# A hybrid decoder step on one core: order of scores, turns and sample steps in its two attention stages

## The chip, the cores and the metric

One Trainium2 chip, one of its cores. The metric is the device time of one execution in microseconds (us). The engines are TensorE (PE; its weight loads are shown as PEld), VectorE (DVE), ScalarE (ACT), GpSimd (POOL) and SyncE (SP, which starts most transfers).

## What is computed

Two layers over 1024 prompt tokens and 32 sample tokens (8 sequences of 4), model width 1024, all in float32. The reference, cut to what matters:

```
for i in range(2):
    mk, mv = memory_kv(mem)                   # 256 memory tokens, 4 heads of 64
    z = rms_norm(x) @ w_in                    # layer 0: q (12 heads), k, v (4 heads), xq; layer 1: u, v, xq
    if i == 0: o = sliding_window_attention(q, k, v, alibi, sinks)   # window 128, blocks of 128 queries
    else:      o = u * (tril(w_s) @ rms_norm(gelu(v)) + b_s)         # chunks of 128
    xo = softmax(xq @ mk.T) @ mv
    x = x + concat([o, xo]) @ w_out
    x = x + (silu(causal_conv3(h @ w_g)) * (h @ w_u)) @ w_down       # d_ff 2816
```

The sample group does the same against its own caches (128 window keys and 256 memory keys for each sequence).

## The kernel before, in words

Everything but the attention stages is long streams of products. A float32 product is made of three matmuls of rounded halves (`products`, L634 to L636: high by high, high by low, low by high) of 128x128 by 352 columns. A `chunk` is 8 such products (24 matmuls) into one of 3 column ranges, a `unit` is 3 chunks. POOL cuts the low halves of the weights (L486), ACT the high ones (L1222), SP streams `raw`.

**Attention** (`prompt_attention(l)`, one function on each engine, in the same order on all). Layer 0 has M = 32 pairs: 8 of memory attention ("mem"), then 24 of window attention ("swa"); layer 1 has M = 8, all mem. A pair is two items n = 2it and 2it+1, each one query block of 128 by two heads. For one item: `scores(n)` on PE (L982, into PSUM bank 2(n%2) and the next), `top(n)` on DVE (the maximum; for swa it also adds the bias, L1976, for mem L1986), `exps(n)` on ACT (L1437), `scale(n)` on DVE (the reciprocal, L1990), `normalise(n)` on POOL (L570), `turn(n)` on PE (16 small transposes for a pair, L1008), `take(n)` on ACT (copies the turned weights into `p_t`, L1222), `values(n)` on PE (L1027), `out(p)` on DVE (L1996). The loops are staggered: iteration `it` scores pair `it` and turns and multiplies pair `it - 2`. `take` of an even item waits for both turns of the pair; `values` of an even item waits for that take and for `out` of the pair before. The first pair of every window head, b = 0, has no keys ahead of its first block: its scores are shorter, and two iterations later it turns 12 tiles and not 16.

On PE an iteration is, before: for `it` 3 to 9 turn, turn, scores(2it), scores(2it+1); for `it` from 10 scores(2it), turn, turn, scores(2it+1). Then follow one sample step, if the table has one, and the two values (in layer 1 the sample step stands after the values).

**Sample steps.** The sample group's attention is cut into steps that are put into the iterations by the tables `PE_STEPS`, `ACT_STEPS`, `DVE_STEPS`, `POOL_STEPS`, which count from `SAMPLE_AT[layer]`. On PE these are window scores (L815 with `s_k`), memory scores (`s_mk`), turns of the sample's weights (L854, L859, L868), window values (one matmul of the new keys, L873, and 8 of the cache, L815 with `s_v`), memory values (`s_mv`) and the turning back of the outputs (L899 to L910). ACT copies each of them out, DVE places the outputs in `z` ("outputs").

**Lead-in.** Before the loop come the first pairs, together with the last normalisation sets (`z_set`, `z_norm`), the turning of v into `v_tok` (`turn_values`, `take_values`) and of the sample's rows. POOL makes the bias tables (L561) and clears `q_pad` and `sp_pad` between its normalisations. In layer 1 the gating (`gate`) stands ahead of the loop.

**Lead-out.** The attention's outputs are cut into halves: `cut(e)` on ACT (`h_hi`, L1222), `low(e)` on DVE (`h_lo`, L2004), e = 8c + position in `CUT_ORDER`. In layer 0 tiles 6 and 7 (memory heads) come first. PE does the first `AHEAD` tiles of chunk 0 of the out-projection inside the loop (`first_outputs`), the rest in `unit(..., cut=l)`, which waits for each tile's `o_done`.

## Time and profile before

| | us |
|---|---|
| median of 3 runs | 2238.39 (2238.03 to 2239.85) |
| the profiled execution, its own time | 2238.22 |
| its span in the trace | 2236.3 |
| PE busy | 2216.7 (99%) |
| DVE, ACT, POOL busy | 1174.1, 664.5, 553.2 |

The page's busy times say which engine bounds the whole. What the change is worth is read in the two attention stages, from about 196 to 310 us and from about 1351 to 1386 us. In a timeline a row stands for the instructions of one kind that follow each other: its start, its length, engine, line, names and count, and in brackets the idle time before it with what ended it. Matmuls are pipelined, so the time that a group takes on PE is from its start to the start of the next row, not its printed length.

### The profile page before, as it was taken

The page shows a single profiled execution, that of the slowest core. Times are in us where ns is not written, and L with a number is a line of the kernel's source. Part 1 is how long each engine was busy: PE and PEld are TensorE (multiplying, and loading weights), DVE is VectorE, ACT ScalarE, POOL GpSimd, SP SyncE. Part 2 cuts the span into 40 slices and gives each one's busy share as a digit, 9 for nine tenths or more (in the row PEclk, how much of TensorE's full clock was granted, in tenths as well). Part 3 has the DMA queues.
Part 4 walks back from the last instruction along what each step waited for, and adds up shares of the span by engine and source line. Part 5 has one row for each costly group of instructions (what it writes and reads, how often), then busy time and mean ns, then how long its engine had stood idle before and what let it go on. Part 6 is the DMA issues. An engine that isn't in the chain of part 4 may idle for free.

```text
span 2236.3 us, 39236 instructions
## 1 busy us (share of the span) xinstructions
PE 2216.7 (99%) x15320; PEld 2142.0 (96%) x15320; DVE 1174.1 (53%) x2164; ACT 664.5 (30%) x1208; POOL 553.2 (25%) x422
## 2 busy tenths in 40 slices
PE   9999999999999999999999999999999999999999
PEld 8997689999999999999999997999999999999999
DVE  8355761745545455444575256165545455454554
ACT  6314962512221122221253226142221122221121
POOL 0004634312221122221252223332221122221221
PEclk9999999999999999999999999999999999999999
DMA  5223001111111011110111130111111111110112
GB/s 189 82 97 141 13 18 43 57 39 47 56 56 34 32 47 56 56 38 29 49 49 61 47 109 18 47 38 57 57 49 37 37 47 56 56 38 28 47 57 91
DMA packets 39305, 123.43 MB, mean 55 GB/s; under 512 B 5328, under 2 KB 13488, under 8 KB 38416
## 3 DMA queue, kind: packets, MB, share of 16 engines
q1 hardware_dynamic: 36384, 113.25, 15.3%
q10 hardware_dynamic: 2832, 8.94, 1.1%
q8 instruction: 62, 1.02, 0.2%
q14 instruction: 27, 0.22, 0.0%
HBM read 115.57 MB, written 8.63 MB: 56 GB/s over the span
## 4 chain that ended last, share of the span: by engine, by line
PE 93%; DVE 3%; ACT 2%; issue 1%; POOL 1%; DMA 0%; SPq 0%; DVEq 0%; ACTq 0%; POOLq 0%
PE ps L634 29%; PE ps L635 29%; PE ps L636 29%; DVE h_lo L1743 2%; ACT s_exp L1437 1%; PE ps L982 1%; PE ps L1027 1%; PE ps L1008 1%; PE ps L815 1%; PE ps L951 1%; ACT p_t L1222 0%; PE ps L803 0%; PE ps L770 0%; DMA x<-in_x_t 0%; PE ps L954 0%
## 5 line engine op out<-in xcount | busy, mean ns | idle before, releaser
L634 PE MATMUL ps<-h_hi,w_hi 128*128 128x352 f32 x3120 | 1013.3, 325 | 4.6 <-DVE h_lo L1743 4.4
L635 PE MATMUL ps<-h_lo,w_hi 128*128 128x352 f32 x3120 | 1000.9, 321 | 0.0
L636 PE MATMUL ps<-h_hi,w_lo 128*128 128x352 f32 x3120 | 1000.4, 321 | 0.0
L486 POOL TENSOR_TENSOR w_lo<-raw,w_hi 128x1024 fp32r<-128x1024 f32 x118 | 298.5, 2530 | 1497.0 <-ACT w_hi L1222 1497.0
L634 PEld LDWEIGHTS ps<-h_hi,w_hi 128*128 128x128 f32 x3120 | 585.8, 188 | 17.2 <-issue 6.2
L635 PEld LDWEIGHTS ps<-h_lo,w_hi 128*128 128x128 f32 x3120 | 586.9, 188 | 0.7
L636 PEld LDWEIGHTS ps<-h_hi,w_lo 128*128 128x128 f32 x3120 | 585.4, 188 | 0.0
L2160 DVE TENSOR_TENSOR x<-x,ps 128x352 f32<-128x352 f32 x528 | 270.8, 520 | 170.5 <-PE ps L636 169.8
L634 PE MATMUL ps<-g_hi,d_hi 128*128 128x352 f32 x1056 | 340.2, 322 | 0.0
L635 PE MATMUL ps<-g_lo,d_hi 128*128 128x352 f32 x1056 | 339.9, 322 | 0.0
L636 PE MATMUL ps<-g_hi,d_lo 128*128 128x352 f32 x1056 | 339.7, 322 | 0.0
L1222 ACT ACTIVATE w_hi<-raw 128x1024 fp32r<-128x1024 f32 (+1 forms) x140 | 145.4, 1040 | 399.4 <-PE ps L636 380.6
L636 PEld LDWEIGHTS ps<-g_hi,d_lo 128*128 128x128 f32 x1056 | 198.7, 188 | 0.0
L635 PEld LDWEIGHTS ps<-g_lo,d_hi 128*128 128x128 f32 x1056 | 198.4, 188 | 0.0
L634 PEld LDWEIGHTS ps<-g_hi,d_hi 128*128 128x128 f32 x1056 | 198.3, 188 | 0.0
L1222 ACT ACTIVATE g_hi<-g_f 128x352 fp32r<-128x352 f32 x132 | 64.2, 498 | 443.5 <-DVE g_f L2147 443.5
L2133 DVE TENSOR_TENSOR a_buf<-ps,rb 128x352 f32<-128x352 f32 x88 | 46.0, 524 | 209.3 <-PE ps L636 209.2
L2086 DVE SCALAR_TENSOR_TENSOR c_buf<-a_buf,conv_c,c_buf 128x1024 f32<-128x1024 f32 x88 | 152.5, 1733 | 2.8
L2147 DVE TENSOR_TENSOR g_f<-c_buf,ps 128x352 f32<-128x352 f32 x132 | 66.5, 519 | 165.5 <-PE ps L636 163.3
L1524 ACT ACTIVATE c_buf<-c_buf 128x1056 f32<-128x1056 f32 x44 | 47.5, 1079 | 264.0 <-DVE c_buf L2089 264.0
L486 POOL TENSOR_TENSOR d_lo<-raw,d_hi 128x1024 fp32r<-128x1024 f32 x44 | 106.4, 2417 | 67.4 <-ACT d_hi L1222 67.4
L1515 ACT ACTIVATE c_buf<-a_buf,conv_c 128x1024 f32<-128x1024 f32 x44 | 54.5, 1238 | 224.8 <-DVE a_buf L2133 224.8
(204 smaller groups left out, 1691.6 us busy)
## 6 DMA issues: line engine op xcount, KB each, us to landing
raw<-in_w SPq DMA_DIRECT2D x181, 512.0 KB, 3.7
s_mk<-in_s_mk SPq DMA_DIRECT2D x2, 2048.0 KB, 9.6
s_mv<-in_s_mv SPq DMA_DIRECT2D x2, 2048.0 KB, 14.4
out_y<-x ACTq DMA_DIRECT2D x7, 528.0 KB
x<-in_x_t SPq DMA_DIRECT2D x2, 1408.0 KB, 11.8
mem_x<-in_mem_t SPq DMA_DIRECT2D x1, 1024.0 KB, 9.0
s_k<-in_s_k SPq DMA_DIRECT2D x2, 512.0 KB, 5.0
s_v<-in_s_v SPq DMA_DIRECT2D x1, 1024.0 KB, 16.2
```

The costliest lines, as they stand in the source:

```text
L486: pool.tensor_tensor(lo, raw[:, slot], hi.bitcast(F32), ALU.subtract).then_inc(prepped, 1)
L634: pe.matmul(out, a, hi_x(k), start=(first and n == 0), stop=False)
L635: pe.matmul(out, a, lo_x(k), start=False, stop=False)
L636: ins = pe.matmul(out, b, hi_x(k), start=False, stop=(last and n == len(ks) - 1))
L1222: return act.activation(out, in_, ACT.Copy)
L1515: act.activation(c_buf[:, s, TS:T], ab[:, 50:50 + SEQ], ACT.Identity, bias=cc[:, 3:4], scale=cc[:, 2:3])
L1524: act.activation(c_buf[:, s], c_buf[:, s], ACT.Silu).then_inc(silued[l], 1)
L1743: STT(out=h_lo[:, k, cs], in0=x[:, k, cs], scalar=gain[:, g_i, k:k + 1], in1=h_hi[:, k, cs].bitcast(F32), op0=ALU.mult, op1=ALU.subtract). ...
L2086: ins = STT(out=cp, in0=ab[:, 48 + j:48 + j + SEQ], scalar=cc[:, j:j + 1], in1=cp, op0=ALU.mult, op1=ALU.add)
L2133: ins = TT(ab[:, at:at + CH], ps[:, c, 0:CH], rb[:, c * CH:(c + 1) * CH], ALU.mult)
L2147: TT(g_f[:, c * CH:(c + 1) * CH], c_buf[:, s, c * CH:(c + 1) * CH], ps[:, 3 + c, 0:CH], ALU.mult).then_inc(freed[1], 1)
L2160: TT(xx, xx, ps[:, down_bank(q, last), 0:CH], ALU.add).then_inc(dn_added, 1)
```

## The change

- For window pairs from iteration 10 on, PE now does both scores ahead of the two turns. Memory pairs keep their order.
- The sample steps of layer 0 begin at iteration 6 and not 8. The window and memory values, five steps at 15 to 19 from the start (iterations 23 to 27), become eight smaller ones at 14 to 21 (iterations 20 to 27); a step does one parity of the sequences (4 matmuls of 8), with the new keys' matmuls spread among them. Outputs stay at iterations 28 to 31.
- In layer 1 the sample steps move later by one to two iterations, and stand ahead of the values and not behind them; all memory scores stand between the two scores of iteration 1.
- Lead-in of layer 0: on ACT `exps(1)` comes ahead of `take_values(0)`, and the copies of the sample's rows ahead of `exps(5)`; on PE the sample's rows and values(0), values(1) come ahead of scores(5). Lead-in of layer 1: `scale(0)` moves into the gating on DVE, ahead of the last multiply.
- `AHEAD` is 4: the out-projection's tiles 0 and 1 are done at iteration M, tiles 2 and 3 at M+1 (12 matmuls of chunk 0 and not 6 stand ahead of the last values). Cuts e = 0, 1 move to iteration M-1, 2 to 4 to M, 5 and 6 to M+1 (before: 0 to 3 at M, 4 to 6 at M+1), on ACT and on DVE.

```diff
--- before.py
+++ after.py
@@ -134,22 +134,30 @@
     return (3 + (q + 1) % 5) if not last else [0, 1, 2, 6, 7][q] if q < 5 else 3 + q % 5
 
 
-SAMPLE_AT = (8, 0)
+SAMPLE_AT = (6, 0)
 PE_STEPS = ({0: ("window scores", 0, 0), 1: ("window scores", 0, 1), 2: ("window scores", 1, 0), 3: ("window scores", 1, 1),
              4: ("window scores", 2, 0), 5: ("window scores", 2, 1), 6: ("memory scores", 0, 0), 7: ("memory scores", 0, 1),
-             8: ("memory scores", 1, 0), 9: ("memory scores", 1, 1), 12: ("window turn",), 13: ("new turn",),
-             14: ("memory turn",), 15: ("window values", 0), 16: ("window values", 1), 17: ("window values", 2),
-             18: ("memory values", 0), 19: ("memory values", 1), 20: ("first outputs",), 22: ("last outputs",)},
-            {0: ("all memory scores",), 3: ("memory turn",), 4: ("all memory values",), 5: ("last outputs",)})
-ACT_STEPS = ({7: ("window exp", 0), 8: ("window exp", 2), 10: ("memory exp",), 12: ("window turn",), 13: ("new turn",),
-              14: ("memory turn",), 16: ("window values",), 19: ("memory values",)},
-             {1: ("memory exp",), 3: ("memory turn",), 4: ("memory values",)})
+             8: ("memory scores", 1, 0), 9: ("memory scores", 1, 1), 11: ("window turn",), 12: ("new turn",),
+             13: ("memory turn",), 14: ("values", 0), 15: ("values", 1), 16: ("values", 2), 17: ("values", 3),
+             18: ("values", 4), 19: ("values", 5), 20: ("values", 6), 21: ("values", 7), 22: ("first outputs",),
+             24: ("last outputs",)},
+            {1: ("all memory scores",), 5: ("memory turn",), 6: ("all memory values",), 7: ("last outputs",)})
+ACT_STEPS = ({7: ("window exp", 0), 8: ("window exp", 2), 10: ("memory exp",), 11: ("window turn",), 12: ("new turn",),
+              13: ("memory turn",), 16: ("window values",), 21: ("memory values",)},
+             {2: ("memory exp",), 5: ("memory turn",), 6: ("memory values",)})
 DVE_STEPS = ({1: ("window bias", 0), 2: ("memory queries", 0), 3: ("window bias", 1), 4: ("memory queries", 1),
               5: ("window bias", 2), 6: ("window top",), 9: ("memory top",), 10: ("window sums",), 11: ("memory sums",),
-              20: ("outputs", 0), 21: ("outputs", 2), 22: ("outputs", 4), 23: ("outputs", 6)},
-             {0: ("memory top",), 2: ("memory sums",), 5: ("outputs", 6)})
-POOL_STEPS = ({10: ("window norm",), 11: ("memory norm",)}, {2: ("memory norm",)})
-AHEAD = 2
+              22: ("outputs", 0), 23: ("outputs", 2), 24: ("outputs", 4), 25: ("outputs", 6)},
+             {2: ("memory top",), 3: ("memory sums",), 7: ("outputs", 6)})
+POOL_STEPS = ({10: ("window norm",), 11: ("memory norm",)}, {3: ("memory norm",)})
+AHEAD = 4
+def cuts_at(layer, it):
+    return {-1: (0, 1), 0: (2, 3, 4), 1: (5, 6)}.get(it - len(item_pairs(layer)), ())
 CUT_ORDER = ([6, 7, 0, 1, 2, 3, 4, 5], [0, 1, 2, 3, 4, 5, 6, 7])
 
 
@@ -868,31 +876,50 @@
                         mm = pe.transpose(ps[:, 7, kc * P:(kc + 1) * P], s_p[:, 3, kc * P:(kc + 1) * P], ident[:, :])
                     mm.then_inc(m["s_turned"], 1)
 
-                def window_values(j, at):
-                    out = ps[:, 7, at:at + 256]
-                    pe.matmul(out, sp_new[:, j, :], v_tok[0:TS, NB, :], start=True, stop=False, skip_group_check=True)
-                    return in_groups(out, sp_pad[:, j, :], lambda b: s_v[:, b, :], False, True, skip=True)
-                def memory_values(kc):
+                def window_values(j, par):
+                    return in_groups(ps[:, 7, 256 * (j % 2):256 * (j % 2) + 256], sp_pad[:, j, :], lambda e: s_v[:, e, :],
+                                     False, True, skip=True, halves=(par,))
+                def new_values(j):
+                    return pe.matmul(ps[:, 7, 256 * (j % 2):256 * (j % 2) + 256], sp_new[:, j, :], v_tok[0:TS, NB, :],
+                                     start=True, stop=False, skip_group_check=True)
+                def memory_values(kc, par):
                     return in_groups(ps[:, 7, 256:512], sp_pad[:, 3 + kc, :], lambda e: s_mv[l][:, kc, e, :],
-                                     kc == 0, kc == 1)
-                if step == "window values":
+                                     kc == 0, kc == 1, halves=(par,))
+                if step == "values":
                     if a == 0:
                         pe.wait_ge(m["s_turned_taken"], 3)
+                    if a == 3:
+                        pe.wait_ge(m["s_o_taken"], 1)
+                    if a == 0:
+                        new_values(0)
+                        window_values(0, 0)
+                    if a == 1:
+                        window_values(0, 1)
+                        new_values(1)
                     if a == 2:
-                        pe.wait_ge(m["s_o_taken"], 1)
-                    mm = window_values(a, 256 * (a % 2))
-                    if a == 1:
-                        mm.then_inc(m["s_pv"], 1)
-                if step == "memory values":
-                    mm = memory_values(a)
-                    if a == 1:
-                        mm.then_inc(m["s_pv"], 1)
+                        window_values(1, 0)
+                        window_values(1, 1).then_inc(m["s_pv"], 1)
+                    if a == 3:
+                        new_values(2)
+                        window_values(2, 0)
+                    if a == 4:
+                        window_values(2, 1)
+                        memory_values(0, 0)
+                    if a == 5:
+                        memory_values(0, 1)
+                    if a == 6:
+                        memory_values(1, 0)
+                    if a == 7:
+                        memory_values(1, 1).then_inc(m["s_pv"], 1)
                 if step == "all memory values":
                     pe.wait_ge(m["s_turned_taken"], 1)
-                    memory_values(0)
-                    memory_values(1).then_inc(m["s_pv"], 1)
+                    for kc in range(2):
+                        for par in range(2):
+                            mm = memory_values(kc, par)
+                    mm.then_inc(m["s_pv"], 1)
                 if step == "first outputs":
                     pe.wait_ge(m["s_o_taken"], 2)
                     for t in range(4):
@@ -983,13 +1010,14 @@
                                            start=True, stop=True)
                     mm.then_inc(m["scored"], 1)
 
-                def first_outputs():
-                    pe.wait_ge(prepped, (S_OUTA, S_OUTB)[l] + 1)
-                    pe.wait_ge(m["exped"], 2 * M)
-                    pe.wait_ge(freed[0], 3 * ((R_OUTA, R_OUTB)[l] // 2))
-                    chunk(0, 0, 0, CUT_ORDER[l][0:AHEAD],
-                          lambda k: pe.wait_ge(m["o_done"], CUT_ORDER[l].index(k) + 1), last=False)
+                def first_outputs(part):
+                    if part == 0:
+                        pe.wait_ge(prepped, (S_OUTA, S_OUTB)[l] + 1)
+                        pe.wait_ge(m["exped"], 2 * M)
+                        pe.wait_ge(freed[0], 3 * ((R_OUTA, R_OUTB)[l] // 2))
+                    chunk(0, 0, 0, CUT_ORDER[l][2 * part:2 * part + 2],
+                          lambda k: pe.wait_ge(m["o_done"], CUT_ORDER[l].index(k) + 1), first=part == 0, last=False)
 
                 def turn(n):
                     kind, q, b = item(l, n)
@@ -1074,24 +1102,28 @@
                         turn(2 * (it - 2) + 1)
                     if it < M and (l == 0 or it > 0):
                         scores(2 * it)
+                    if it < M and pairs[it][0] == "swa":
+                        scores(2 * it + 1)
                     if it >= 2 and (l == 1 or it > 2) and not turns_first:
                         turn(2 * (it - 2))
                         turn(2 * (it - 2) + 1)
-                    if it == M + 1:
-                        first_outputs()
-                    if it < M:
+                    if it >= M:
+                        first_outputs(it - M)
+                    if l == 0 and it == 2:
+                        turn_sample_rows()
+                        values(0)
+                        values(1)
+                    if l == 1 and it == 1:
+                        sample_step(l, *step_of(PE_STEPS, l, it))
+                    if it < M and pairs[it][0] == "mem":
                         scores(2 * it + 1)
-                    if l == 0:
+                    if l == 0 or it > 1:
                         sample_step(l, *step_of(PE_STEPS, l, it))
-                    if it >= 2:
+                    if it >= 2 and (l == 1 or it > 2):
                         values(2 * (it - 2))
                         values(2 * (it - 2) + 1)
-                    if l == 0 and it == 2:
-                        turn_sample_rows()
                     if l == 0 and it in (3, 4):
                         turn_values(it - 1)
-                    if l == 1:
-                        sample_step(l, *step_of(PE_STEPS, l, it))
 
             for l in range(2):
                 m = mx[l]
@@ -1474,8 +1506,8 @@
 
                 if l == 0:
                     exps(0)
+                    exps(1)
                     take_values(0)
-                    exps(1)
                     take_values(1)
                     exps(2)
                     take(0)
@@ -1487,17 +1519,17 @@
                         take(2 * (it - 2) + 1)
                     if it < M:
                         exps(2 * it)
-                        exps(2 * it + 1)
                     if l == 0 and it == 2:
                         act.wait_ge(m["turned"], 3)
                         scopy(k_tok[:, :], ps[0:TS, 7, 0:256]).then_inc(m["turned_taken"], 1)
                         scopy(v_tok[0:TS, NB, :], ps[0:TS, 7, 256:512]).then_inc(m["turned_taken"], 1)
+                    if it < M:
+                        exps(2 * it + 1)
                     if l == 0 and it in (3, 4):
                         take_values(it - 1)
                     sample_step(l, *step_of(ACT_STEPS, l, it))
-                    if it >= M:
-                        for e in range(4 * (it - M), min(4 * (it - M) + 4, 7)):
-                            cut(e)
+                    for e in cuts_at(l, it):
+                        cut(e)
                 for e in range(7, KD * NCH):
                     cut(e)
 
@@ -2035,6 +2067,7 @@
                         bias(q, w)
                         if q == NB:
                             top(1)
+                            scale(0)
                         multiply(q, w)
 
                 if l == 1:
@@ -2049,7 +2082,7 @@
                     top(3)
                     dve.wait_ge(m["z_normed"], 30)
                 for it in range(0 if l == 1 else 2, M + 3):
-                    if 1 <= it <= M:
+                    if 1 <= it <= M and (l == 0 or it > 1):
                         scale(2 * it - 2)
                     if it >= 3:
                         out(it - 3)
@@ -2062,9 +2095,8 @@
                     if l == 0 and 2 <= it < 5:
                         sample_queries(it - 2)
                     sample_step(l, *step_of(DVE_STEPS, l, it))
-                    if it >= M:
-                        for e in range(4 * (it - M), min(4 * (it - M) + 4, 7)):
-                            low(e)
+                    for e in cuts_at(l, it):
+                        low(e)
                 for e in range(7, KD * NCH):
                     low(e)
```

## Rows read from the trace of the kernel before

**Rows 1.** Stages: length; busy PE, PEld, DVE, ACT, POOL; granted clock, DMA share, GB/s
```profile
229.00:301.50 72.50, 70.87 (x1212) 45.23 (x1210) 56.60 (x281) 67.32 (x235) 44.77 (x101) 1.00 0.01 3
...
310.40:1351.00 1040.60, 1038.48 (x6544) 1028.21 (x6542) 527.15 (x854) 268.17 (x381) 264.80 (x134) 1.00 0.15 50
...
sum 2236.30, PE 2216.68 PEld 2141.99 DVE 1174.07 ACT 664.52 POOL 553.22; mean PE 221.67 PEld 214.20 DVE 117.41 ACT 66.45 POOL 55.32
```

**Rows 2.** PE timeline, end of iteration 23 and iteration 24 up to its sample step
```profile
272.11 1.07 PE L815 MATMUL ps<-s_v,sp_pad 128*32 128x256 f32 x16
273.11 1.09 PE L1027 MATMUL ps<-p_t,v_tok 128*64 128x128 f32 x16
274.14 0.45 PE L982 MATMUL ps<-z 64*64 64x64 f32 x8
274.52 0.72 PE L1008 MATMUL ps<-ident,s_exp 64*128 64x64 f32 x16
275.16 0.56 PE L982 MATMUL ps<-z 64*64 64x192 f32 x8
275.65 0.69 PE L873 MATMUL ps<-v_tok,sp_new 32*128 32x256 f32 x2
276.27 1.07 PE L815 MATMUL ps<-s_v,sp_pad 128*32 128x256 f32 x16
```

**Rows 3.** PE timeline, the start of iteration 10 and the end of iteration 31
```profile
229.08 0.56 PE L982 MATMUL ps<-z 64*64 64x192 f32 x8
...
299.59 0.56 PE L982 MATMUL ps<-z 64*64 64x192 f32 x8
300.35 1.15 PE L1027 MATMUL ps<-p_t,v_tok 128*64 128x128 f32 x16 [0.21 <-ACT p_t L1222]
301.43 0.78 PE L1008 MATMUL ps<-ident,s_exp 64*128 64x64 f32 x16
```

**Rows 4.** PE timeline, iteration 8: turns, scores, window scores of the sample, values
```profile
222.31 1.01 PE L1008 MATMUL ps<-ident,s_exp 64*128 64x64 f32 x16
223.25 1.03 PE L982 MATMUL ps<-z 64*64 64x64 f32 x16
224.21 0.75 PE L815 MATMUL ps<-s_k,q_pad 128*32 128x160 f32 x16
224.90 1.09 PE L1027 MATMUL ps<-p_t,mem_v 128*64 128x128 f32 x16
```

**Rows 5.** POOL timeline, lead-in of layer 0
```profile
205.37 2.00 POOL L561 TENSOR_SCALAR bias<-nd_p 128x256 f32<-128x256 f32 x4
...
208.57 1.87 POOL L570 TENSOR_SCALAR s_exp<-s_exp,stat 128x256 f32<-128x256 f32 x4
```

**Rows 6.** PE timeline, lead-in of layer 0, second turn of iteration 4
```profile
210.49 0.46 PE L1008 MATMUL ps<-ident,s_exp 64*128 64x64 f32 x8 [0.35 <-POOL s_exp L570]
```

**Rows 7.** DVE timeline, filling q_pad in layer 0 and in layer 1
```profile
209.10 1.37 DVE L1867 COPY q_pad<-z 64x32 f32<-64x32 f32 x4
...
1340.40 0.74 DVE L1867 COPY q_pad<-z 64x32 f32<-64x32 f32 x4
```

**Rows 8.** PE timeline, lead-out of layer 0: values of M; chunk 0 after values of M+1
```profile
303.27 1.14 PE L1027 MATMUL ps<-p_t,v_tok 128*64 128x128 f32 x16 [1.07 <-ACT p_t L1222]
...
307.47 0.43 PE L634 MATMUL ps<-h_hi,w_hi 128*128 128x352 f32 x1
```

**Rows 9.** ACT timeline, lead-out of layer 0: four cuts
```profile
303.60 1.66 ACT L1222 ACTIVATE h_hi<-z 128x352 fp32r<-128x352 f32 x4
```

**Rows 10.** DVE timeline, lead-out of layer 0: four lows, and the lows behind the last out
```profile
304.12 1.84 DVE L2004 TENSOR_TENSOR h_lo<-z,h_hi 128x352 fp32r<-128x352 f32 x4 [1.19 <-ACT h_hi L1222]
...
308.94 5.32 DVE L2004 TENSOR_TENSOR h_lo<-z,h_hi 128x352 fp32r<-128x352 f32 x12 [0.56 <-ACT h_hi L1222]
```

**Rows 11.** PE timeline, layer 1, iteration 3: turn of the sample's memory weights
```profile
1363.59 0.44 PE L868 MATMUL ps<-ident,s_p 128*128 128x128 f32 x2 [0.82 <-POOL s_p L583]
```

**Rows 12.** The page's DMA issues: KB each, median us from issue to landing
```profile
s_v<-in_s_v SPq DMA_DIRECT2D x1, 1024.0 KB, 16.2
```

## The prediction, on record before the result

> **What bounds the kernel now.** Read the table by stages first [rows 1]. Over the whole span PE is busy 2216.7 of 2236.3 us, and in the long streams it is the only engine that matters: 6544 matmuls in 1040.6 us, 0.16 us each. The change touches none of those but 12 matmuls that change place. What it can win or lose lies in two attention stages of some 110 and 35 us. In the largest part, 229 to 301.5 us, PE is busy 70.9 and ACT 67.3 of 72.5 us: two engines are nearly full, so what decides is how they hand work to each other within one iteration. That is read in the timeline.
>
> The pieces of a full window iteration on PE, from start to start [rows 2]: a score 0.49 (275.16 to 275.65; with the short keys of b = 0 0.38, 274.14 to 274.52), the turns 0.64 (to 275.16), the values 1.03 (273.11 to 274.14), one matmul of new keys 0.62, eight sequences of cached values 1.00. Without a sample step that is 0.49 + 0.64 + 0.49 + 1.03 = 2.65. Iteration 31 has none, and there the hand-over shows [rows 3]: the turns are done at 299.59, the second score starts, and the values start only at 300.35, after waiting 0.21 for ACT's copy of the turned weights. So the values can't start sooner than 0.76 us after the turns, and the 0.49 of the second score is cover inside that 0.76. Values after a wait take 1.08 (to 301.43). Iterations 10 to 31 together, from the start of 10 to the turns of 32, take 301.43 - 229.08 = 72.35 us [rows 3].
>
> **The loop of layer 0, iterations 10 to 31.** With both scores ahead of the turns, nothing but the sample step stands between turns and values. An iteration is now the larger of its work, 2.65 + s, and 0.49 + 0.49 + 0.64 + 0.76 + 1.08 = 3.46, which binds when the step s is under 0.76. For b = 0 the scores take 0.11 less (3.35). Iterations that turn 12 tiles and not 16 copy, turn and multiply three quarters: work 0.49 + 0.49 + 0.48 + 0.77, about 2.25, and with the hand-over about 2.98 (estimated: the copy too is three quarters or less).
> - Values in pieces, iterations 20 to 24: s is 1.12, 1.12, 1.00, 1.12, 1.00 (halves of 1.00, plus 0.62 for new keys [rows 2]). These are set by work: 3.66 + 3.77 + 3.25 + 3.77 + 3.54 = 18.0.
> - The other 17 have s of 0 to 0.69 (the pieces of 25 to 27 are 0.50; a window-scores step 0.69 [rows 4], the memory ones, turns and outputs less): 9 full at 3.46, 3 with b = 0 at 3.35, 5 of 12 tiles at 2.98, which is 31.1 + 10.1 + 14.9 = 56.1.
> - ACT's sample exponentials (two window ones together in iteration 13) make ACT late once or twice: +0.3, by its fill of 67.3 in 72.5 [rows 1]; bounds 0 and 0.8.
>
> Sum 74.4, against 72.35: **+2.1**, although 1.4 of sample work (two window steps) has left this stretch. In words: the peaks of iterations 23 to 25 (each held a step of 1.62) are flattened, but the lost cover costs 0.1 to 0.5 in most other iterations. Bounds: if the hand-over needed no cover at all, PE's waits of this stage would go too, 72.5 - 70.9 = 1.6 [rows 1], and with the 1.4 of sample work that is -3.0; if ACT falls behind more often than reckoned, +3.0.
>
> **Iterations 6 and 7** get the two window steps. A memory iteration has slack only in its turns: 0.94 in row 222.31 against 0.64 of work, so 0.30 [rows 4]. Each step costs 0.69 - 0.30 = 0.39, together **+0.8** (bounds 0 and 1.4). Would the caches be there? The last is 16.2 us from issue to landing [rows 12], issued at the start of this stage, by 197; the first step would come two memory iterations ahead of 224.21, at about 218. It is covered by some 5 us.
>
> **Lead-in of layer 0.** PE and ACT trade places so that scores(5) no longer makes the values wait. But POOL makes two bias tables from 205.37 (2.00 us), clears `sp_pad`, and normalises items 4 and 5 at 208.57 to 210.44 [rows 5]; the second turn of iteration 4 waits for that at 210.49 [rows 6]. Nothing in this chain moves: normalise(3), ahead of the bias tables, waits for exps(3), which waits for the first takes as before. Whatever PE gains before 210.5 it waits away there: **0** (bounds -1.0, were POOL's start to move, and +0.3).
>
> **Lead-out of layer 0.** Two cuts now stand on ACT ahead of the takes of M, and two lows on DVE ahead of scale and out of M. Before, ACT began the take of M 0.65 before the values at 303.27 [rows 8], at 302.6. From there, with 0.41 a cut [rows 9] and 0.46 a low [rows 10]: cut(1) ends at 303.4, low(1) at 304.0, `out`, which the values of M wait for, at 304.5. So the values of M start at about 304.6 and not 303.27. POOL's two normalisations of the last pair, 0.94 each [rows 5], start behind scale at 304.3 and end at 306.2, so the last turns end at 306.6; then six matmuls (0.95) and the values of M+1 (1.03) end at 308.6, not at 307.47 [rows 8]. What is left of chunk 0 was 18 matmuls, 2.87, to 310.34. Now it is 12, 1.9, but the last tile waits for the last values' out, cut and low: before, that low started at 308.94 [rows 10] and ended 1.9 after 307.47. So chunk 0 ends 1.9 + 0.1 + 0.48 behind 308.6, at 311.1: **+0.8**. The six matmuls do fill the gap of 1.07 at 303.27, but what they fill is given back twice. Bounds: -0.9, if all of the six matmuls is won, and +1.5.
>
> A rule of the Trainium skill speaks against this place: by the page SBUF — State Buffer (section SBUF: two separate sides) VectorE and GpSimd share one pair of ports, held exclusively, when a VectorE instruction with two SBUF inputs meets a GpSimd one that reads SBUF; a low is such an instruction, and three of them now fall beside POOL's last normalisations. By it the two would take turns, and the total would be that of the third rival below. The trace of before shows no low beside a normalisation.
>
> **Layer 1.** The turn of the sample's memory weights stood ahead of its time and waited 0.82 for POOL, then took 0.37 [rows 11]. Two iterations later POOL is long done, and as the turn stands inside an iteration with 0.30 of slack [rows 4], 0.8 + 0.3 go. The memory scores move from the lead-in's chain to between two scores that wait for ACT; I take 0.3 of their two us (bounds 0 and 0.8). The memory values cost the same later. Its lead-out has the same edit as layer 0's: +0.8. Together **-0.6** (bounds -2.5 and +0.5).
>
> **Sum.** 2.1 + 0.8 + 0 + 0.8 - 0.6 = +3.1 on the profiled execution's 2238.22, which is 0.17 below the median; 2241.3, or 2241.5 at the median. I say 2241.3.
>
> **The rivals.** A measurement of this kernel can tell about 0.2% (4.5 us) from no change.
> - *No visible effect in the loop*: ACT's copies come early enough because its own work comes earlier (top and exponential of the second item start 0.64 sooner). For it speaks that ACT is full in long runs; against it that the 0.76 is from the turns, with ACT idle or nearly so. Loop and lead-outs then cancel against layer 1: 2238.5. Chance 0.2.
> - *Faster*: the hand-over binds nowhere and the flattened peaks count in full, -3.0 in the loop, +0.8, -0.9 in each lead-out, -1.4 in layer 1: 2238.2 - 5.4 = 2232.8. It decides if the values can follow the turns within about 0.5 us, against the 0.76 seen. Chance 0.07.
> - *Slower*: in the lead-outs the lows 2 to 4 on DVE now fall beside POOL's last two normalisations, and if they take turns, three lows of 0.46 [rows 10] come on top, about 1.3 in each lead-out: 2241.3 + 2.6 = 2243.9. It decides from 0.8 each. The nearest rows are copies on DVE, 1.37 us for four while POOL works and 0.74 while it rests [rows 7], so the two do slow each other in some pairs; against it, only lows that truly overlap and are on the path to the last turn or to the matmuls count. Chance 0.18.
> - *My forecast*: 0.55.
>
> Range: from 2235.5 to 2244.8; it leaves out the full gain, and what goes beyond the third rival. Within it are all of rival one, most of my own case. The chance of faster by over 0.2% (under 2233.9) is the second rival's, 0.07; of slower by over 0.2% (over 2242.9) most of the third and a small part of mine, 0.2; the rest, 0.73, is within.
>
> **What would show it.** In the trace after: the values of window iterations start 0.7 to 0.8 behind the turns' end, with a wait for `p_t` before them in iterations 11 to 19 and 25 to 31 (right) or with none (rival one); iterations 10 to 31 at about 74.4 us; iterations 6 and 7 at 3.4; the turn behind POOL in the lead-in of layer 0 still at about 210.5; DVE idle at low(0) and low(1) while scale waits, and a short wait for the last tile in chunk 0; no wait for POOL at L868 in layer 1. The prediction falls if the hand-over shrinks below the step lengths, or if DVE and POOL run the lead-outs otherwise than reckoned.

## The result and the profile after

The kernel after took 2246.84 us (median of 8 runs, 2245.36 to 2247.75), the kernel before beside it 2238.96 us (8 runs, 2237.93 to 2240.85): a ratio of 1.0033 with a 95% interval of 1.0024 to 1.0042. It is slower by 7.9 us, beyond the forecast of 2241.3 and beyond the range. (Of all executions on record one stood apart, of e11 below: 3636.62 us at a mean granted clock of 0.556; it is left out.) The profiled execution after has a span of 2244.8 us against 2236.3 us [rows 1], 8.5 us more.

Lengths of stages in the two traces say where these 8.5 us are. All are taken between starts of matmuls, the first from layer 0's first scores:

| stage | before | after | change | predicted |
|---|---|---|---|---|
| layer 0, up to the start of iteration 10 | 32.67 | 33.07 | +0.40 | +0.8 |
| iterations 10 to 31 | 72.35 | 77.30 | +4.95 | +2.1 |
| turns of iteration 32 to the end of chunk 0 | 9.01 | 11.35 | +2.34 | +0.8 |
| layer 1, first scores to the end of chunk 0 | 37.31 | 37.70 | +0.39 | -0.6 |
| the three stretches around them | | | +0.42 | 0 |

The last row is -0.48 ahead of the first scores, +0.70 between the layers and +0.20 behind chunk 0; the traces below differ by as much there.

Each kernel has one trace, and in six of the fourteen (e1, e3, e4, e5, e10, e11) TensorE ran at a granted clock of 0.50 (1.2 GHz) for 3.4 us (e3: 6.8) at the start of layer 1's gating. From the gating's first product with `ws_t` to layer 1's first scores these six took 19.45 to 19.74 us (e3: 21.21), the other eight 18.17. So it costs 1.3 to 1.6 us, and it lies outside the stages of the table. Before's trace has its low stretch elsewhere, at 11.6 to 15.0 us; of other executions only the mean granted clock is on record. Whole times follow it: of the 29 runs of before beside e1, the nine at 1.000 took 2237.63 to 2238.53 us, the three at 0.998 took 2240.51 to 2241.17. So the readings below go by the lengths of stages first, and compare whole times at like mean clock.

**The loop.** PE's timeline after, iterations 15 to 18 (columns as in [rows 2]):

```profile
249.44 0.72 PE L1036 MATMUL ps<-ident,s_exp 64*128 64x64 f32 x16
250.84 1.15 PE L1055 MATMUL ps<-p_t,v_tok 128*64 128x128 f32 x16 [0.69 <-ACT p_t L1254]
251.92 0.88 PE L1009 MATMUL ps<-z 64*64 64x192 f32 x16
252.73 0.72 PE L1036 MATMUL ps<-ident,s_exp 64*128 64x64 f32 x16
256.84 0.55 PE L862 MATMUL ps<-ident,s_p 128*128 128x128 f32 x3 [3.40 <-POOL s_p L586]
257.32 1.36 PE L1055 MATMUL ps<-p_t,v_tok 128*64 128x128 f32 x16
258.61 1.56 PE L1009 MATMUL ps<-z 64*64 64x192 f32 x16
260.10 0.90 PE L1036 MATMUL ps<-ident,s_exp 64*128 64x64 f32 x12
```

The first four rows are the mechanism of the prediction: both scores in one row, turns from 249.44 to 250.08, the values 0.76 later. The fifth was not foreseen: the turn of the sample's window weights waits 3.40 us for GpSimd. GpSimd's own timeline shows what it does meanwhile:

```profile
252.33 0.72 POOL L578 TENSOR_SCALAR s_exp<-s_exp,stat 128x128 f32<-128x128 f32 x2 [0.84 <-DVE stat L2022]
253.75 0.93 POOL L578 TENSOR_SCALAR s_exp<-s_exp,stat 128x256 f32<-128x256 f32 x2 [0.70 <-DVE stat L2022]
254.65 0.89 POOL L569 TENSOR_SCALAR bias<-nd_p 128x256 f32<-128x256 f32 x2
255.64 1.15 POOL L586 TENSOR_SCALAR s_p<-s_p,s_stat 128x160 f32<-128x160 f32 x3
```

These are iteration 16 on GpSimd: pair 16, a bias table, then the sample's window weights. TensorE, in iteration 17, is at the turns of pair 15. Three windows: ahead of the wait, with most of it, and behind it (length, busy PE, PEld, DVE, ACT, POOL; granted clock, DMA share, GB/s):

```profile
250.00:254.00 4.00, 2.76 (x54) 1.94 (x50) 3.48 (x22) 3.85 (x15) 2.20 (x6) 1.00 0.02 4
254.00:258.00 4.00, 1.16 (x15) 0.99 (x17) 0.69 (x6) 3.02 (x11) 3.51 (x9) 1.00 0.00 0
258.00:261.40 3.40, 3.40 (x39) 2.08 (x35) 2.08 (x9) 0.35 (x2) 0.59 (x2) 0.50 0.00 0
```

TensorE was busy 1.16 of 4.00 us, and then worked at a granted clock of 0.50 (1.2 GHz) until 261.4: values took 1.29 from start to start and not 1.08, scores 1.49 and not 0.81.

**The lead-out of layer 0**, on PE, then on DVE and POOL:

```profile
306.30 0.71 PE L1036 MATMUL ps<-ident,s_exp 64*128 64x64 f32 x16
308.70 0.40 PE L642 MATMUL ps<-h_hi,w_hi 128*128 128x352 f32 x1 [1.69 <-DVE h_lo L2036]
...
310.30 1.98 PE L1055 MATMUL ps<-p_t,v_tok 128*64 128x128 f32 x16
312.21 0.87 PE L1036 MATMUL ps<-ident,s_exp 64*128 64x64 f32 x16
...
314.17 1.09 PE L1055 MATMUL ps<-p_t,v_tok 128*64 128x128 f32 x16
...
317.06 0.43 PE L642 MATMUL ps<-h_hi,w_hi 128*128 128x352 f32 x1 [0.17 <-DVE h_lo L2036]
```

```profile
308.03 0.96 DVE L2036 TENSOR_TENSOR h_lo<-z,h_hi 128x352 fp32r<-128x352 f32 x2 [1.58 <-ACT h_hi L1254]
...
309.76 1.77 DVE L2036 TENSOR_TENSOR h_lo<-z,h_hi 128x352 fp32r<-128x352 f32 x3 [0.17 <-ACT h_hi L1254]
```

```profile
309.16 2.72 POOL L578 TENSOR_SCALAR s_exp<-s_exp,stat 128x256 f32<-128x256 f32 x4 [3.19 <-DVE stat L2022]
```

The order is the predicted one: the first tile waits for low(0) and low(1), GpSimd for the scale behind them, the last tile for its low. But the last four normalisations take 2.72 us (2.72 in layer 1 too). In the lead-out of before they took 1.84, with VectorE nearly idle beside them:

```profile
302.46 1.84 POOL L570 TENSOR_SCALAR s_exp<-s_exp,stat 128x256 f32<-128x256 f32 x4 [0.77 <-DVE stat L1990]
```

And the clock fell again behind the wait of 1.69:

```profile
305.20:309.20 4.00, 2.29 (x35) 1.94 (x36) 2.35 (x12) 4.00 (x13) 0.81 (x3) 1.00 0.01 2
309.20:312.60 3.40, 3.40 (x29) 2.69 (x29) 2.44 (x6) 1.31 (x4) 3.23 (x8) 0.50 0.00 0
```

**The rest as predicted, or nearly.** In the lead-in of layer 0 the second turn of iteration 4 still ends TensorE's gain in a wait for GpSimd, and in layer 1 the turn of [rows 11] waits for nobody:

```profile
209.94 0.46 PE L1036 MATMUL ps<-ident,s_exp 64*128 64x64 f32 x8 [0.44 <-POOL s_exp L578]
```

```profile
1375.35 0.44 PE L876 MATMUL ps<-ident,s_p 128*128 128x128 f32 x2
...
1386.48 0.40 PE L642 MATMUL ps<-h_hi,w_hi 128*128 128x352 f32 x1 [1.41 <-DVE h_lo L2036]
...
1389.71 0.46 PE L1036 MATMUL ps<-ident,s_exp 64*128 64x64 f32 x8 [0.61 <-POOL s_exp L578]
```

### The profile page after: what moved, and what is told of

It reads as the page before. It is cut to its first block, busy times and chain, and to the rows that moved or that the text cites. A ratio compares the mean times of both kernels' runs of the same rounds, so it can differ in the third digit from the quotient of the medians.

```text
span 2244.8 us, 39236 instructions
## 1 busy us (share of the span) xinstructions
PE 2218.9 (99%) x15320; PEld 2144.1 (96%) x15320; DVE 1173.1 (52%) x2164; ACT 664.8 (30%) x1208; POOL 555.7 (25%) x422
## 4 chain that ended last, share of the span: by engine, by line
PE 91%; DVE 3%; ACT 3%; issue 1%; POOL 1%; DMA 1%; SPq 0%; DVEq 0%; ACTq 0%; POOLq 0%
PE ps L642 29%; PE ps L643 28%; PE ps L644 28%; DVE h_lo L1775 2%; PE ps L1055 1%; PE ps L1009 1%; ACT s_exp L1469 1%; PE ps L1036 1%; ACT p_t L1254 0%; PE ps L823 0%; PE ps L978 0%; DMA x<-in_x_t 0%; ACT h_hi L1314 0%; ACT x_sq L1350 0%; PE ps L811 0%
```

## Experiments

Each ratio is to the kernel before, run beside it. "Loop" is from layer 0's first scores to the values of iteration 31 (before 103.94 us, after 109.29), "lead-out" from there to the end of chunk 0 (10.09 and 12.43), "layer 1" the row of the table above (37.31 and 37.70).

| run | median us | ratio (95%) | loop | lead-out | layer 1 |
|---|---|---|---|---|---|
| e1_norm_early | 2241.82 | 1.0012 (1.0003 to 1.0021) | 105.01 | 11.75 | 37.71 |
| e2_lead_out_back | 2243.16 | 1.0018 (1.0009 to 1.0027) | 110.43 | 10.08 | 36.09 |
| e3_scores_back | 2245.99 | 1.0031 (1.0020 to 1.0043) | 107.45 | 11.75 | 37.72 |
| e4_only_scores | 2242.08 | 1.0011 (1.0002 to 1.0020) | 105.31 | 10.08 | 37.30 |
| e5_norm_early_scores_back | 2241.53 | 1.0009 (1.0000 to 1.0018) | 103.43 | 11.74 | 37.70 |
| e6_lead_out_too | 2237.86 | 0.9996 (0.9987 to 1.0005) | 103.48 | 10.11 | 36.07 |
| e8_fillers | 2245.65 | 1.0032 (1.0021 to 1.0043) | 108.04 | 11.75 | 37.71 |
| e9_lows_later | 2240.71 | 1.0010 (1.0001 to 1.0018) | 105.01 | 12.44 | 36.91 |
| e10_copied_lows | 2241.44 | 1.0009 (1.0001 to 1.0018) | 105.02 | 11.19 | 37.15 |
| e11_layer1_only | 2238.76 | 0.9997 (0.9989 to 1.0006) | 103.98 | 10.09 | 36.11 |
| e12_gate_filled | 2236.83 | 0.9991 (0.9982 to 1.0000) | 103.46 | 10.10 | 36.06 |
| e13_layer1_filled | 2237.24 | 0.9992 (0.9983 to 1.0001) | 105.16 | 10.10 | 36.06 |

**e1_norm_early**: the change, with GpSimd's step one iteration earlier.

```diff
-POOL_STEPS = ({10: ("window norm",), ...
+POOL_STEPS = ({9: ("window norm",), ...
 # DVE: "window sums" 10 -> 9, "memory top" 9 -> 10
```

> The changed kernel with one thing moved: GpSimd normalises the sample's window weights one iteration earlier (15, not 16), with the sums that it needs. My theory: the 3.40 us wait of the window turn in iteration 17, and the stretch at 1.2 GHz behind it (258 to 261.4 us), come from that step standing behind iteration 16's normalisations and bias table. Then that wait shrinks to at most the 0.76 of the hand-over and the low clock is gone: 2.7 + 1.4 = 4.1 us less, about 2242.7 us. Rival: the loop loses its time to the hand-over alone and the stall only bundles it, so that the waits come back elsewhere: at most 1.5 us less, 2245.3 or more.

```profile
251.78 1.14 POOL L586 TENSOR_SCALAR s_p<-s_p,s_stat 128x160 f32<-128x160 f32 x3
```

```profile
253.05 0.72 PE L1036 MATMUL ps<-ident,s_exp 64*128 64x64 f32 x16
253.94 0.52 PE L862 MATMUL ps<-ident,s_p 128*128 128x128 f32 x3 [0.17 <-ACT s_p L1424]
```

The wait of 3.40 is 0.17, the granted clock stays at 1.00 in the loop and in the lead-out, and the loop is 4.28 us shorter: the theory, and not its rival. This one entry of a table was more than half of the loss. What is left, by the traces, is 0.4 + 0.7 + 1.7 + 0.4 = 3.2 us over before, by the medians 2.9. In the lead-out TensorE waits the same 1.69 us for the same low as after, and this time at full clock: its 0.68 us less (11.75 and 12.43) are the price of the low clock there.

**e2_lead_out_back**: the change with the old lead-out (`AHEAD = 2`, the old cuts).

```diff
-    return {-1: (0, 1), 0: (2, 3, 4), 1: (5, 6)}.get(...)
+    return {0: (0, 1, 2, 3), 1: (4, 5, 6)}.get(...)
 # and first_outputs at M+1 alone
```

> The changed kernel with the lead-outs of both layers as before (2 tiles ahead, cuts and lows 0 to 3 at M, 4 to 6 at M+1). From the traces the new lead-outs cost 2.3 us in layer 0 and 1.3 in layer 1: 3.6 less, about 2243.2 us, with no stretch at 1.2 GHz near 309 us. Rival (the prediction's own sizing, 0.8 a layer): 1.6 less, 2245.2 us.

The median fell by 3.68 us, as expected. The lead-out is 2.35 us shorter and layer 1 1.6 us: the new lead-out as a whole costs in both layers. (In this execution the clock stayed low twice as long, 6.8 us, behind the 3.40 us wait, hence the longer loop.)

**e3_scores_back**, **e4_only_scores**: the change with the second score behind the turns again, and the kernel before with nothing but the scores together.

```diff
-                    if it < M and pairs[it][0] == "swa":
-                        scores(2 * it + 1)
                     if it >= 2 and ... not turns_first:
 # e3; the scores behind the turns are then made for every pair. e4 is the reverse, on before
```

> The changed kernel with the second score of a window pair behind the turns again, all else as changed. Theory of the hand-over (values 0.76 us after the turns): the waits of 0.69 before the values in iterations without a sample step fall to about 0.2, those with steps of 0.5 to 0.7 vanish; the stall in iteration 17 is GpSimd's and stays. 2.5 to 4 us less, about 2243.5 us. Rival (the order costs nothing, ACT's other work sets the pace): under 1 us less, 2246 or more.

> The kernel before, with only the two scores of a window pair put together ahead of the turns. By the hand-over, iteration by iteration, 3.1 us more than before: 2242 us, and no stall at the window turn, since its step stands two iterations behind its normalisation. Rival (order costs nothing): within 0.5 us of before.

e4 is the cleaner of the two: the loop is 1.37 us longer, and the other two stages keep their lengths. Its median is 3.2 us above the before beside it (2238.90), as expected, but more than the stage shows. The mean clock has the rest: six of e4's eleven runs are at 0.998, three of 29 of before. At like clock the difference is 1.1 us at 1.000 (one run of e4 against nine), 1.6 at 0.999 and 1.5 at 0.998 (medians). So the order costs 1.4 us where it acts, less than half of the 3.1 reckoned; the rest of the median is more time at low clock, in places that no trace shows, and e1, with the same order, has no run at 0.998. e3 missed its expectation: its median is only 0.85 us below after's, which is what the rival said. Its loop is 1.84 us shorter than after's, but its gating had 6.8 us at low clock.

**e5_norm_early_scores_back** and **e6_lead_out_too**: e1 and e3 together, then with e2 as well.

> The changed kernel with the window normalisation early and the scores in the order of before: what is left of the change in the loop are the earlier and smaller sample steps, and the lead-ins and lead-outs. If stall and order are separate causes their gains add: 4.1 + 4.3 = 8.4 us less than the changed kernel, about 2238.4. If the stall had only taken the place of the order's waits, the sum is well under the two, about 2240.5.

> As the run before it, with the lead-outs of before too. What is left of the change: earlier and smaller sample steps, the lead-ins, layer 1's later sample steps. Sum of the causes: 3.6 less again, 2234.8 us, 0.15 to 0.2% faster than before. Rival: the rest of the change is worth nothing, 2238 to 2239 us.

From e1 to e5 the loop loses 1.58: the price of the scores' order again. The medians hardly show it (0.3 us), as five of e5's eleven runs are at a mean clock of 0.998 and none of e1's; at 1.000 the medians are 1.6 us apart (two runs and five). So e5 came out 3.1 us above its expectation: it had taken 4.3 us for the order. From e5 to e6 the lead-out loses 1.63 and layer 1 1.63, and the median 3.7, as expected; e6 itself came out at the rival's time. What is left in e6 of the change, the earlier and smaller sample steps and layer 1's order, gains 0.46 and 1.24 by the stages. At a mean clock of 1.000 e6 is 1.8 us below before (four runs and eight, medians); over all runs its time can't be told from before's.

**e8_fillers**: the change with 24 extra transposes of the identity ahead of the window turn and 14 ahead of layer 0's first tile, which nothing reads.

```diff
+                    pe.wait_ge(m["o_taken"], 15)
+                    for _ in range(24):
+                        pe.transpose(ps[:, 6, 256:384], ident[:, :], ident[:, :])
                     pe.wait_ge(m["s_normed"], 1)
 # the 14 stand likewise at the head of first_outputs
```

> The changed kernel with idle TensorE filled: 24 transposes of a constant into an unread part of PSUM while it waits for the window turn, 14 while layer 0's first out-projection tiles wait. The waits' ends belong to other engines and stay. If the low clock behind them is a cost of its own, the granted clock stays at 2.4 GHz in both places and the time falls by 1.4 + 0.7 = 2.1 us, to about 2244.7. If the low clock costs nothing (the work behind it waits for others anyway), no change.

```profile
253.89 2.84 PE L861 MATMUL ps<-ident 128*128 128x128 f32 x24
257.37 0.55 PE L865 MATMUL ps<-ident,s_p 128*128 128x128 f32 x3 [0.64 <-POOL s_p L586]
257.85 1.09 PE L1062 MATMUL ps<-p_t,v_tok 128*64 128x128 f32 x16
258.87 0.88 PE L1012 MATMUL ps<-z 64*64 64x192 f32 x16
```

The turn comes no sooner, but what follows runs at full clock, as everything in this execution: scores 0.81 again. Loop and lead-out are 1.25 and 0.68 us shorter, the profiled execution as a whole 2.04, as expected, the median 1.19. So the low clock was a cost of its own behind each wait, and not the wait's whole cost. That the fillers kept the clock up is borne out in the loop alone, where about the same wait (3.25 to 3.40 us) brought the low clock in after, e2 and e3. In the lead-out it isn't: e1, e3, e5 and e10 have about the same wait there (1.62 to 1.69 us), no fillers, and a clock of 1.00.

**e9_lows_later**, **e10_copied_lows**: e1 with lows 0 and 1 behind scale and out of M on VectorE; and e1 with the lows 2 to 4 made a copy of the high half, which leaves the low halves of these tiles out.

```diff
# e9, on VectorE alone
-                    for e in cuts_at(l, it):
+                    for e in {0: (0, 1, 2, 3, 4), 1: (5, 6)}.get(it - M, ()):
# e10
+                    if 2 <= e < 5:
+                        dve.tensor_copy(h_lo[:, k, cs], h_hi[:, k, cs]) ...
```

> This is e1 (the change with GpSimd's window norm a step earlier) with VectorE's low halves of the last five tiles split otherwise: tiles 0 and 1 are made in the last iteration but one less, that is one iteration later, behind the scale and the output, so that they do not run beside GpSimd's last four normalisations. Theory A (VectorE and GpSimd slow each other in the lead-out): GpSimd's last four normalisations go from 2.72 us towards the 1.84 us of the kernel before, the stretch from the values of iteration 31 to chunk 0's 24th product falls from 11.75 us to about 10.4 us in layer 0 and by about 1.2 us in layer 1, and the time is about 2239.0 us. Rival B (the lead-out is long because its order puts six products and the values in TensorE's queue ahead of the last normalisations): the stretch keeps its 11.7 us within 0.3 us, time 2241.5 us. Rival C (the lows, now later, are awaited by the six products): the stretch is longer, 12.5 us or more, time 2243 us.

> This is e1 with the low halves of tiles 2 to 4 replaced by a copy of the high half, a VectorE instruction with one input instead of two; it leaves the low halves' values of those tiles out, everything else is kept. Theory A (it is the two-input form of the subtraction that keeps GpSimd waiting): GpSimd's last four normalisations take about 1.85 us instead of 2.72 us, the last transposes come about 0.8 us earlier, and each layer gets back about 0.9 us, time 2240.0 us. Rival B (the normalisations are long because of something else, such as the values' own outputs or ScalarE's writes): the 2.72 us stay, and the time stays within 0.5 us of 2241.8 us.

GpSimd's last four normalisations of layer 0 in e1, e9 and e10:

```profile
305.20 2.72 POOL L578 TENSOR_SCALAR s_exp<-s_exp,stat 128x256 f32<-128x256 f32 x4 [3.19 <-DVE stat L2022]
```

```profile
302.95 2.54 POOL L578 TENSOR_SCALAR s_exp<-s_exp,stat 128x256 f32<-128x256 f32 x4 [0.95 <-DVE stat L2022]
```

```profile
305.25 2.18 POOL L578 TENSOR_SCALAR s_exp<-s_exp,stat 128x256 f32<-128x256 f32 x4 [3.19 <-DVE stat L2022]
```

Both theories were half right, and both medians missed: 2240.71 us where 2239.0 was expected, and 2241.44 where 2240.0 was, the latter within its rival's 0.5 us. In e10 the copies shorten the normalisations by 0.54 and each layer by 0.56 us (layer 0: turns of iteration 32 to the end of chunk 0 10.11 and not 10.67), so VectorE's form does slow GpSimd, but they still take about 0.3 more than the 1.84 of before. In e9 the normalisations start 2.25 us sooner and layer 1 is 0.80 shorter, though lows now meet them all the same (2.54 us). In layer 0 e9's TensorE waited 1.88 for the lows and its clock fell (306.0 to 309.4); the stretch was 0.7 longer.

**e11_layer1_only**: the kernel before with layer 1's order alone.

```diff
-            {0: ("all memory scores",), 3: ("memory turn",), 4: ("all memory values",), 5: ("last outputs",)})
+            {1: ("all memory scores",), 5: ("memory turn",), 6: ("all memory values",), 7: ("last outputs",)})
+                            scale(0)      # in the gating
```

> This is the kernel before with only layer 1's part of the change: the new order of the sample's work beside layer 1's first iterations and the scale of iteration 0 inside the gate; scores, lead-outs and layer 0 stay as before. Theory A (this part gains what the prediction gave it without its lead-out, 1.4 us, and what the run with all other parts undone showed, 1.2 us): chunk 0's 24th product of layer 1 comes 36.1 us behind layer 1's first scores instead of 37.31 us, time 2237.7 us. Rival B (the gain needs layer 0's parts or is made up for at the end of the layer): 37.3 us, time as before.

The stage gives the 1.20 us as expected. The median doesn't show it: it is 0.1 us above the before beside it (2238.64). Only one of e11's eleven runs is at a mean clock of 1.000, against twelve of 29 of before; its trace had the low clock in the gating.

**e12_gate_filled**, **e13_layer1_filled**: e6 and e11 with six extra transposes at that place.

```diff
+                        if q == 0:
+                            pe.wait_ge(freed[1], 3 * ((R_INB + IN_B) // 2))   # moved up
+                            for _ in range(6):
+                                pe.transpose(ps[:, 4, 0:P], ident[:, :], ident[:, :])
```

> This is e6_lead_out_too (layer 0's smaller steps and layer 1's new order, without the four things that cost) with six extra transposes of the identity, whose result nothing reads, ahead of the sample's products in layer 1's gating, where TensorE waits 0.59 us for the first copy and then works 32 columns at a time. Theory A (the stretch at 1.2 GHz that some executions of every kernel show at the start of this gating comes from the thin work there): the extra transposes fill the wait at no cost, the stretch stays away in all executions, and the median falls from 2237.9 us to what e6's undisturbed executions took, 2236.5 us. Rival B (the stretch comes whatever TensorE does there): the median stays at 2237.9 us, up to 0.3 us more for the fillers.

> This is e11_layer1_only (the kernel before with layer 1's new order alone) with the same six extra transposes in the gating. Theory A: median 2236.9 us, the lowest of e11's executions, instead of 2238.8 us. Rival B: 2238.8 us, as e11.

The gating in e11, then in e12:

```profile
1325.00:1329.50 4.50, 3.92 (x36) 3.35 (x35) 0.81 (x2) 3.97 (x5) 2.85 (x2) 1.00 0.71 229
1329.50:1332.90 3.40, 3.40 (x19) 2.29 (x17) 0.42 (x2) 1.63 (x3) 1.92 (x2) 0.50 1.00 414
```

```profile
1325.00:1329.50 4.50, 4.50 (x38) 4.08 (x37) 0.53 (x1) 2.92 (x4) 1.79 (x1) 1.00 0.45 138
1329.50:1332.90 3.40, 3.40 (x30) 2.74 (x30) 0.71 (x2) 2.67 (x4) 3.00 (x3) 1.00 0.98 400
```

The 18.17 us from the first `ws_t` product to the first scores are there in e12 and e13, but e6 had them too without fillers, so the traces alone don't settle it. The other runs speak for theory A: e12's reach from 2235.43 to 2237.71 us (11), e6's from 2236.30 to 2240.54 (11), and the median is 1.0 lower; e13's median is 1.5 below e11's (its profiled execution had 3.4 us at 1.2 GHz in the lead-in of layer 0, hence the loop of 105.16). With the fillers 15 of 22 runs are at a mean clock of 1.000, without them 5 of 22. At 1.000 e12 (nine runs, median 2236.60) and e6 (four, 2236.43) are alike. e12 has the lowest median, 0.09% below before (2238.93 beside it), at the edge of what its interval can tell.

## Why the prediction was wrong, by its own steps

- **The step that failed is the costing of the loop, for the sample's turns.** It gave a step of 0 to 0.69 us the length of its work and asked only whether its neighbours cover it. It did not put the new tables beside each other: GpSimd's window norm stayed at 10 while TensorE's window turn went from 12 to 11. As TensorE turns pair it - 2 while GpSimd normalises pair `it`, a lead of one iteration asks for what GpSimd does one pair later than TensorE needs otherwise; before, the lead was two. Measured: a wait of 3.40 and not 0.17, and about 1.0 behind it through the clock, 4.3 us in all (after to e1). Iteration 17, reckoned at 3.46, took 6.69 us.
- **The hand-over was right as a mechanism and its sum too large.** The 0.76 us between turns and values is there to the hundredth (249.44 and 250.84). Without the wait the loop costs +0.67 (e1, 73.02 against 72.35) and not +2.1. The term mis-sized is the pair of scores: I took 2 x 0.49, and one row of both takes 0.81 (251.92 to 252.73), so a full iteration is 0.81 + 0.64 + 0.76 + 1.08 = 3.29 and not 3.46, and one with b = 0 3.19 and not 3.35; over 9 and 3 iterations that is 2.0 us too much. Against it, ACT made TensorE late by about 1.0 us and not 0.3, beyond its bound of 0.8 (iterations 14, 15 and 28 took 3.53, 3.44 and 3.45); the five iterations of the values took 17.9 and not 18.0. That is the 1.4. The order by itself costs 1.37 (e4) to 1.58 us (e1 to e5); the earlier and smaller sample steps win 0.9 back in this stretch (e5, 71.43 against 72.35).
- **Iterations 6 and 7** cost 1.03 and not 0.8 (6.90 for 5.87): iteration 6, whose turns take about 0.75 before and after, pays the whole step. Then 0.56 came back in iteration 8, whose turns no longer take 0.94 [rows 4] but 0.64.
- **Lead-in of layer 0**: 0.07 gained, so 0 was right, for the stated reason.
- **Lead-outs**: the chain was the right one, its price 1.66 us and 1.6 us (e1, e5 to e6) and not 0.8 each. The term mis-sized is GpSimd's last four normalisations: 2.72 us, where my sum had 1.9 and before took 1.84. Counted from the turns of iteration 32, e1's start where I put them (2.86 and 2.9 behind), and the last turns end 6.03 behind and not 5.2: the whole excess of 0.86 stands there. (Before's chunk 0 ends at 310.44; I had 310.34.) That is the third rival's mechanism, and it came true at two thirds of its size, 0.9 and not 1.3 us. The Trainium skill's page SBUF — State Buffer (section SBUF: two separate sides) states that whichever of the two starts first has the port pair for its whole instruction, while the other waits. Laid end to end the four normalisations and three lows would be 1.84 + 1.40 = 3.24 us (before, each with the other engine at rest or nearly so); they took 2.72. So the trace agrees in direction, but at least 0.5 us of them ran side by side. In layer 0 the clock added 0.7 to this.
- **Layer 1** without its lead-out gained 1.20 us (e11) where I said 1.4.
- **TensorE's clock stood nowhere in the sum.** In the profile of before it is 1.00 in both stages, and no step asked what a wait would do to it. It cost 1.25 us in the loop and 0.68 in the lead-out of the profiled execution (after to e8).
- **The first rival's total** doesn't follow from the terms: with 0 in the loop, 0.8 + 0.8 - 0.6 is +1.0 and gives 2239.2, not 2238.5. Nothing here hangs on it.

With the one table entry mended, the change is at 2241.82 us (e1), and the sum said 2241.3; but that agreement is luck: by the stages, 0.4 us too much ahead of iteration 10 and 1.4 too much in the loop stand against 0.9 too little in the lead-out and 1.0 too little in layer 1.

What stays open: of each lead-out's 1.6 us, e9 gets 0.8 back by an earlier start of the normalisations and e10 0.55 by their shorter length, and no run did both, so it isn't shown whether these add up. Nor is it shown why the low clock comes in some executions and not in others, in the gating and behind the lead-out's wait, or why the runs of e4 and e5 have more of it than those of before and e1.

## What to carry to other kernels

When a table moves steps of several engines, write for every producer and consumer which pair each engine is at in that iteration, before and after; here a hand-over that lost one iteration of lead was a stall of an iteration (3.40 us), though its step is 0.5 us long. Cost work that moves next to like work by its length in company, not alone (two scores 0.81 us and not 0.98). And ask of every new TensorE wait what the granted clock is behind it: of the 4.3 us here about 1.0 was not the wait itself.

## What the runs showed of the hardware

- Behind the TensorE wait for the sample's window weights (3.40 us in after, busy 1.16 of 4.00; 3.39 in e2, 3.25 in e3) its granted clock was 0.50 for 3.4 us in after and e3 and for 6.8 us in e2; with 24 extra transposes in the wait it was 1.00 (e8). Behind the lead-out's wait for the lows it was 0.50 in after (1.69 us, busy 2.29 of 4.00) and e9 (1.88 us), and 1.00 in e1, e3, e5 and e10 (1.62 to 1.69 us): the same wait in the same work does not always bring it. At the start of the gating it was 0.50 in six of twelve traces, behind a wait of 0.58 us with TensorE busy 3.92 of 4.50 us, 1.7 us of it on products of 32 columns (e11). The page TensorE: Matmul & The Clock Gate of the Trainium skill (Part 1) has the clock set by how busy TensorE has been recently; these traces agree in that each of these low stretches came behind a wait or sparse work, and don't show what decides it.
- A low stretch of 3.4 us cost 1.25 us in the loop (after to e8), 0.68 in the lead-out (after to e1) and 1.3 to 1.6 in the gating. The runs of before reach over 5.1 us (2236.38 to 2241.49, beside e12), the slower ones at the lower mean clock.
- GpSimd's four normalisations (one input, in SBUF) take 1.84 us beside a nearly idle VectorE, 2.72 beside three two-input subtractions on it and 2.18 beside three copies.
